# First scores inside the projection of the band's values, and half of the last additions of x on TensorE

## The chip, the cores and the metric

The program runs on the eight cores of one Trainium2 chip at once. Each core works on its own share of one layer, with no exchange between them while it runs. The metric is the device time of the slowest core, in microseconds (us). The engines are TensorE (PE, matrix products into PSUM), VectorE (DVE), ScalarE (ACT), GpSimd (POOL) and SyncE (SP), which here issues the DMAs.

## The reference, cut to what matters

One layer of an encoder trunk, width 1024, for a prompt of 2048 rows and eight short streams of 16 new rows each. Eight heads ("group A", the forgetting attention) see all earlier keys; eight heads ("group B", the band) see nine chunks of 64 keys.

```python
def trunk_layer(x, ...):
    h = rmsnorm(x, norm_mix_pre)
    qa, ka, va, logf, qb, kb, vb = project_in(h, w_in, b_forget)   # one product, split by columns
    oa = fox_fn(qa, ka, va, logf)      # scores + (C[t] - C[s]), softmax, times values; C = cumsum(logf)
    ob = band_fn(qb, kb, vb)           # scores + relative bias in the band, softmax, times values
    mix = concat(rmsnorm(oa), rmsnorm(ob)) @ w_out
    x = x + rmsnorm(mix, norm_mix_post)
    h = rmsnorm(x, norm_ffn_pre)
    ff = (silu(h @ w_gate) * (h @ w_up)) @ w_down
    return x + rmsnorm(ff, norm_ffn_post)
```

## The kernel before, in words

Every product is made of three passes: each operand is split in a high part (a copy in the engine's reduced float form) and a low part (what is left), and high x high, low x high and high x low are added in PSUM. ACT makes the high parts (`split_high`, `w_high`, `first_high`, `high_fox`), DVE the low ones (`split_low`, `w_low`, `first_low`, `low_fox`).

The program has three stages, and every engine ends a stage at a common barrier (the branch rows in an engine's order).

- `front` projects. Tiles come in a fixed list: keys and values of A, queries, keys of the band, and last seven tiles of the band's values (`vb` 0 to 6, 24 products each, L78 to L80). ACT evicts a tile (L559) and SP stores it (L282). Beside them DVE sums the logarithms of the forget gates (`key_sums`, `cache_sums`, L717 to L730). SP stores those sums to HBM as `mid_neg_c` (L301, `rows_out`), then loads the first key pieces (L924, `attention_in`) and the sums again, spread over the partitions, as the bias of a job (`load_bias`, L944).
- `attend` runs 18 jobs by a list written out ahead (`attend_order`). A job is a block of 128 queries of two heads in groups of up to four key tiles. A group goes score on PE (L1301, 6 products, with L1307 on a diagonal) to PSUM; bias and running minimum on DVE (L1597); exponentials of a whole job on ACT (L1453); turn on PE (L1350, transposes); copies of the turned tile by ACT and DVE (L1464, L1608); product with the values on PE (L1386). Scores run two jobs ahead of turns. At the stage's end ACT and DVE also prepare the first operands of the next stage, at places in the list that constants name (`HIGH_AT`, `LOW_HALF_AT`, `FIRST_AT`, `FIRST_LOW_AT`).
- `tail` does the output projection, the gate and up products (L1956 to L1958, 22 units, of which the first two alternate over the parts of the input), the down products (L1994 to L1996), and the last normalisation. At the very end DVE multiplies y by the row factor and adds x in five parts (L2257, L2259, `OUT_PARTS`), and SP stores each part (L1869).

`N` below is the number of jobs, and the list's places are pairs (job, group). The weights of the last projection (`w_high`, `w_low`) are split one unit ahead of their use; `SPLIT_AFTER` says after which of the eight output columns which unit follows.

## Time and profile before

| what | us |
|---|---|
| median of two runs | 716.13 (715.99 to 716.27) |
| the profiled execution | 718.26 |
| its slowest core, span (core 4) | 716.1 |
| the other cores' spans | 704.8 to 714.8 |
| PE busy on core 4 | 662.4 (92%) |
| DVE, ACT, POOL busy | 375.0, 307.0, 24.7 |

The profile is of core 4. The stage of attention begins on PE at 321.65 and the tail at 467.33, counted from the span's start.

### The profile page before, as it was taken

Reading aid. Unit: us, or ns where it says so; the run is one execution under the profiler, and the core shown is the slowest. Engines: PE = TensorE matmul, PEld = TensorE weight load, DVE = VectorE, ACT = ScalarE, POOL = GpSimd, SP = SyncE. Lnnn points to the kernel's source line nnn. Section 1 sums busy time; section 2 is a strip of 40 time slices with the busy share of each in tenths; the row PEclk is TensorE's granted clock in tenths of the full one; section 3 lists DMA queues with packets and bytes.
Section 4 is the critical chain, followed back from the end, with each engine's and each line's share of the span. In section 5 each row is a group of like instructions: output and inputs, shape, how many; then the busy total and the mean of one; then the engine's idle time right before and its main releaser. Section 6 shows DMA issues by size and latency. Waiting matters only on the chain. (4 is left out here: it accounts for less than half of the span.)

```text
span 716.1 us, 14008 instructions; the slowest of 8 cores (704.8 to 716.1 us)
## 1 busy us (share of the span) xinstructions
PE 662.4 (92%) x5853; PEld 614.1 (86%) x5853; DVE 375.0 (52%) x706; ACT 307.0 (43%) x504; POOL 24.7 (3%) x56
## 2 busy tenths in 40 slices
PE   3999999999999998997998888878999999999994
PEld 3999899899999998865886766677999999999994
DVE  3582450531305325419887565876767666646323
ACT  5561422331113310224985764855555444454320
POOL 1100000010000000004002000000000000000000
PEclk9999999999999999998999998999899999999998
DMA  8720532141313631696688745556146545636201
GB/s 254 265 87 30 175 73 94 58 147 54 105 52 117 200 104 38 162 291 185 195 224 169 201 135 181 207 182 235 59 152 221 180 173 173 223 144 243 81 1 63
DMA packets 48007, 106.28 MB, mean 148 GB/s; under 512 B 9552, under 2 KB 27616, under 8 KB 41520
## 3 DMA queue, kind: packets, MB, share of 16 engines
q1 hardware_dynamic: 47944, 105.38, 46.3%
q8 instruction: 47, 0.77, 0.4%
q14 instruction: 16, 0.13, 0.1%
HBM read 90.89 MB, written 14.48 MB: 147 GB/s over the span
## 5 line engine op out<-in xcount | busy, mean ns | idle before, releaser
L78 PE MATMUL frt_pp<-frt_xh,kept_split 128*128 128x264 f32 (+3 forms) x352 | 109.5, 311 | 11.8 <-DVE frt_xl L673 11.4
L80 PE MATMUL frt_pp<-frt_xh,kept_slab 128*128 128x264 f32 (+3 forms) x352 | 108.0, 307 | 0.0
L79 PE MATMUL frt_pp<-frt_xl,kept_split 128*128 128x264 f32 (+3 forms) x352 | 107.9, 307 | 0.0
L78 PE MATMUL frt_pp<-frt_wv_hi,frt_xh 128*128 128x260 f32 (+3 forms) x328 | 99.7, 304 | 1.9 <-DVE frt_wv_lo L679 1.9
L79 PE MATMUL frt_pp<-frt_wv_lo,frt_xh 128*128 128x260 f32 (+3 forms) x328 | 98.9, 302 | 0.0
L80 PE MATMUL frt_pp<-frt_wv_hi,frt_xl 128*128 128x260 f32 (+3 forms) x328 | 98.8, 301 | 0.0
L78 PEld LDWEIGHTS frt_pp<-frt_xh,kept_split 128*128 128x128 f32 x352 | 67.3, 191 | 14.8 <-issue 11.4
L2124 DVE TENSOR_TENSOR tail_wl<-kept_rows,tail_wh 128x2048 fp32r<-128x2048 f32 (+1 forms) x22 | 54.4, 2473 | 38.3 <-ACT tail_wh L2009 38.3
L665 DVE SCALAR_TENSOR_TENSOR kept_more<-frt_pp,frt_rrow 128x512 f32<-128x512 f32 (+3 forms) x32 | 19.1, 598 | 101.5 <-PE frt_pp L80 101.3
L79 PEld LDWEIGHTS frt_pp<-frt_xl,kept_split 128*128 128x128 f32 x352 | 67.6, 192 | 2.9
L80 PEld LDWEIGHTS frt_pp<-frt_xh,kept_slab 128*128 128x128 f32 x352 | 67.4, 192 | 3.0
L78 PEld LDWEIGHTS frt_pp<-frt_wv_hi,frt_xh 128*128 128x128 f32 (+1 forms) x328 | 59.5, 181 | 5.8 <-issue 2.2
L79 PEld LDWEIGHTS frt_pp<-frt_wv_lo,frt_xh 128*128 128x128 f32 (+1 forms) x328 | 59.4, 181 | 3.7
L80 PEld LDWEIGHTS frt_pp<-frt_wv_hi,frt_xl 128*128 128x128 f32 (+1 forms) x328 | 59.5, 181 | 3.6
L1464 ACT ACTIVATE att_pts<-att_pt 128x512 f32<-128x512 f32 (+3 forms) x77 | 37.5, 522 | 39.0 <-PE att_pt L1350 38.9
L1958 PE MATMUL tail_pg<-kept_odd_high,tail_wl 128*128 128x272 f32 x176 | 51.8, 294 | 0.0
L2009 ACT ACTIVATE tail_wh<-kept_rows 128x2048 fp32r<-128x2048 f32 (+1 forms) x22 | 45.3, 2058 | 14.3 <-PE tail_pg L1958 14.3
L1958 PE MATMUL tail_pg<-tail_hh,tail_wl 128*128 128x272 f32 x176 | 50.8, 288 | 0.0
L1453 ACT ACTIVATE att_sx<-att_sx,att_nm 128x640 f32<-128x640 f32 (+4 forms) x34 | 46.2, 1364 | 3.7 <-DVE att_nm L1597 3.7
L555 ACT ACTIVATE kept_more<-frt_pp,kept_more 128x8 f32<-128x8 f32 (+1 forms) x17 | 4.6, 269 | 100.8 <-PE frt_pp L80 100.8
L1386 PE MATMUL att_po<-att_pts,kept_values 128*64 128x128 f32 x656 | 43.3, 285 | 0.4 <-ACT att_pts L1464 0.4
L1350 PEld LDWEIGHTS att_pt<-kept_eye,att_sx 64*128 64x128 f32 x656 | 25.2, 141 | 21.5 <-ACT att_pts L1464 12.7
(332 smaller groups left out, 1543.4 us busy)
## 6 DMA issues: line engine op xcount, KB each, us to landing
kept_rows<-in_w_gu SPq DMA_DIRECT2D x15, 1024.0 KB, 5.0
kept_raw<-in_w_slab SPq DMA_DIRECT2D x24, 512.0 KB, 5.1
kept_rows<-mid_neg_c SPq DMA_DIRECT2D x8, 1024.0 KB, 10.7
kept_rows<-in_x_ctx SPq DMA_DIRECT2D x7, 1024.0 KB, 8.7
kept_raw<-in_w_gu SPq DMA_DIRECT2D x7, 1024.0 KB, 4.8
kept_rows<-in_w_dn SPq DMA_DIRECT2D x5, 1408.0 KB, 6.0
kept_raw<-in_w_dn SPq DMA_DIRECT2D x3, 1408.0 KB, 6.3
out_va<-kept_more SPq DMA_DIRECT2D x16, 256.0 KB, 2.2
```

The costliest lines, as they stand in the source:

```text
L78: nc.tensor.matmul(out, a_hi(k), b_hi(k), start=(k == 0), stop=False, skip_group_check=True)
L79: nc.tensor.matmul(out, a_hi(k), b_lo(k), start=False, stop=False, skip_group_check=True)
L80: last = nc.tensor.matmul(out, a_lo(k), b_hi(k), start=False, stop=(k == kk - 1), skip_group_check=True)
L555: nc.scalar.activation(fcol[0:rows, c, :], pp[e % NPP][0:rows, 1, w - H:w], ACT.Copy, scale=rcol[0:rows, c:c + 1]).then_inc(s_fe, 1)
L665: nc.vector.scalar_tensor_tensor(so[e % NSO][:, 0:halves * w].rearrange("p (h w) -> p h w", h=halves), pp[e % NPP][:, 0:halves, 0:w], SCAL ...
L1350: last = nc.tensor.transpose(pt[x][:, to:to + 64], sx[n % NSX][r, e, c:c + P], eye[r, r])
L1386: last = nc.tensor.matmul(po[n % 2][r, 0:P], vv[u][:, kt - (0 if fox(p) else BT0), r], pts[G % NPT][:, e, j, :], start=(g == 0 and j == 0) ...
L1453: nc.scalar.activation(sx[n % NSX][:, e, :w], sx[n % NSX][:, e, :w], ACT.Exp, bias=nm[n % NSX][:, e:e + 1], scale=-1.0, accum_out=sums[n % ...
L1464: nc.scalar.activation(pts[G % NPT][:, :, 0:k, 64 * x:64 * x + 64], pt[x][:].rearrange("p (e j q) -> p e j q", e=2, q=64)[:, :, 0:k, :], A ...
L1958: last = nc.tensor.matmul(out, l_wt[:, a, k, :], hh[k], start=False, stop=(k == KD - 1), skip_group_check=True)
L2009: nc.scalar.activation(split(q)[0][:, 0:cols], raw[q % NR][:, 0:cols], ACT.Copy).then_inc(s_wh, 1)
L2124: nc.vector.tensor_tensor(split(q)[1][:, 0:cols], raw[q % NR][:, 0:cols], f32(split(q)[0][:, 0:cols]), ALU.subtract).then_inc(s_wl, 1)
```

## The change

Three edits.

**Early scores.** The scores of jobs 0 and 1 (eight groups) move out of the attention's list. PE makes them inside `front`, two groups behind each of the tiles `vb` 2 to 5 (`early_score`), in PSUM banks that the projection leaves free; DVE adds the bias behind its sums; ACT raises job 0 behind the eviction of `vb` 4 and job 1 behind that of `vb` 5 (`early_exps`). The key pieces are loaded and split earlier for it, and the bias of job 0 is loaded as soon as the sums are stored, on which SP now waits.

**Order around the output projection.** `HIGH_AT`, `LOW_HALF_AT`, `FIRST_AT` and `FIRST_LOW_AT` move one place later, one split moves into the tail, and unit 2 of the output weights is split ahead of `rescaled_high` and `rescaled_low`. The first two units of gate and up start with the two products that need the high half of h (`s_hh`) before the one that needs the low half (`s_hl`).

**The end.** Four parts in place of five. For tiles 4 to 7 DVE only multiplies; PE adds x and y with the identity in PSUM, and ACT copies the sums out.

```diff
+        EARLY = {2: [(0, 0), (0, 1)], 3: [(0, 2), (0, 3)], 4: [(1, 0), (1, 1)], 5: [(1, 2), (1, 3)]}
+        S = [[pp[0][:, 1, :], pp[1][:, 1, :]], [pp[2][:, 1, :], plf[:]]]
...
                     sp.wait_ge(s_scan, 3)
-                    sp.dma_start(neg_c, ncp).then_inc(s_out, 16)
-                    sp.wait_ge(s_cs, 3)
-                    sp.dma_start(t["csum"], css).then_inc(s_out, 16)
+                    sp.dma_start(neg_c, ncp).then_inc(l_neg, 16)
+                    sp.wait_ge(s_out, 16)
+                    sp.wait_ge(s_cs, 1)
+                    sp.wait_ge(l_neg, 16)
                     load_bias(sp, neg_c, kept, 0)
+                    sp.wait_ge(s_cs, 3)
+                    sp.dma_start(t["csum"], css).then_inc(s_out, 16)
...
+                def early_score(n, g):
...
+                    pe.wait_ge(kept.piece_low, 2 + tiles[-1] // 4)
+                    if k >= 2:
+                        pe.wait_ge(kept.biased, 2 * (k - 1))
+                    keys = [kept.split[:, x * SEQ + c0:x * SEQ + c0 + w] for x in range(2)]
+                    for x, (a, b) in enumerate(((kept.q_high, keys[0]), (kept.q_high, keys[1]), (kept.q_low, keys[0]))):
+                        for e in range(2):
+                            r = slice(64 * e, 64 * e + 64)
+                            last = nc.tensor.matmul(S[e][k % 2][:, :w], a[r, q], b[r, :], start=(x == 0), stop=(x == 2 and not diag),
+                                                    skip_group_check=True)
...
+                def early_exps(n):
...
+                        act.wait_ge(kept.biased, 2 * (S0[n + 1] - 1) + e + 1)
+                        nc.scalar.activation(kept.sx[n][:, e, :w], kept.sx[n][:, e, :w], ACT.Exp, bias=kept.nm[n][:, e:e + 1], scale=-1.0,
...
-    SCALE_AT, HIGH_AT, LOW_HALF_AT = (NJOB - 2, 0), (NJOB - 2, 0), (NJOB - 2, 1)
+    SCALE_AT, HIGH_AT, LOW_HALF_AT = (NJOB - 2, 0), (NJOB - 2, 1), (NJOB - 1, 0)
...
-        FIRST_AT = {(NJOB - 2, 1): 0, (NJOB - 1, 0): 1, (NJOB - 1, 1): 2}
-        FIRST_LOW_AT = {(NJOB - 1, 0): 0, (NJOB - 1, 1): 1}
+        FIRST_AT = {(NJOB - 1, 0): 0, (NJOB - 1, 1): 1}
+        FIRST_LOW_AT = {(NJOB - 1, 1): 0}
...
-    OUT_PARTS = [slice(0, 2), slice(2, 4), slice(4, 6), slice(6, 7), slice(7, 8)]
+    OUT_PARTS = [slice(4, 6), slice(6, 8), slice(0, 2), slice(2, 4)]
...
-        SPLIT_AFTER = {0: 2, 2: 3, 3: 4, 5: 5}
+        SPLIT_AFTER = {0: 3, 3: 4, 5: 5}
...
                 for k in range(KD):
+                    pe.wait_ge(s_hh, k + 1)
+                    for (_, h_w, l_wt), out, a in units:
+                        nc.tensor.matmul(out, h_w[:, a, k, :], hh[k], start=(k == 0), stop=False, skip_group_check=True)
+                        nc.tensor.matmul(out, l_wt[:, a, k, :], hh[k], start=False, stop=False, skip_group_check=True)
                     pe.wait_ge(s_hl, k + 1)
...
                 totals(2)
+                pe.wait_ge(s_y, KD - POST + 6)
+                for x in range(KD // 2):
+                    nc.tensor.matmul(end_bank(x), kept.eye[:], xo[:, KD // 2 + x, :], start=True, stop=False, skip_group_check=True)
+                for x in range(KD // 2):
+                    pe.wait_ge(s_sc, KD + x // 2 + 1)
+                    nc.tensor.matmul(end_bank(x), kept.eye[:], y[:, KD // 2 + x, :], start=False, stop=True, skip_group_check=True)\
+                        .then_inc(s_end, 1)
...
                 root(2)
+                for x in range(KD // 2):
+                    act.wait_ge(s_end, x + 1)
+                    nc.scalar.activation(y[:, KD // 2 + x, :], end_bank(x), ACT.Copy).then_inc(s_joined, 1)
...
                     nc.vector.tensor_tensor(y[:, part, :], y[:, part, :], wide, ALU.mult).then_inc(s_sc, 1)
+                    if x < 2:
+                        continue
```

On PE, the start of attention stands like this before: the last product of `vb` 6 (L80), the two branches of the barrier, all scores of jobs 0 and 1 (L1301 and L1307), then the first turn (L1350).

```order
L80 MATMUL frt_pp<-frt_wv_hi,frt_xl 16x512
L244 UNCONDITIONAL_BRANCH
L1251 UNCONDITIONAL_BRANCH
L1301 MATMUL att_s<-kept_split,kept_small 128x384 x6
L1301 MATMUL att_s<-kept_split,kept_small 128x512 x18
L1307 MATMUL att_s<-kept_small 128x128 x4
L1301 MATMUL att_s<-kept_split,kept_small 128x512 x24
L1307 MATMUL att_s<-kept_small 128x128 x4
L1350 MATMUL att_pt<-kept_eye,att_sx 128x64 x12
```

After, the first turn (L1411 there) follows the branches at once:

```order
L80 MATMUL frt_pp<-frt_wv_hi,frt_xl 16x512
L249 UNCONDITIONAL_BRANCH
L1314 UNCONDITIONAL_BRANCH
L1411 MATMUL att_pt<-kept_eye,kept_sx 128x64 x12
```

and behind the last product of `vb` 2 stand the first two groups (L505), ahead of the first product of `vb` 3:

```order
L80 MATMUL frt_pp<-frt_wv_hi,frt_xl 128x512
L505 MATMUL frt_pp<-kept_split,kept_small 128x384 x6
L505 MATMUL frt_pp<-kept_split,kept_small 128x512
L505 MATMUL frt_plf<-kept_split,kept_small 128x512
L505 MATMUL frt_pp<-kept_split,kept_small 128x512
L505 MATMUL frt_plf<-kept_split,kept_small 128x512
L505 MATMUL frt_pp<-kept_split,kept_small 128x512
L505 MATMUL frt_plf<-kept_split,kept_small 128x512
L78 MATMUL frt_pp<-frt_wv_hi,frt_xh 128x512
```

What moved: the 56 products of the eight groups left the stage's start for four places between the value tiles. On SP, the stores and loads around the forget sums stand like this before, from the store of `vb` 0 to that of `vb` 2:

```order
L282 DMA out_vb<-kept_more 128x512
L299 DMA out_lfT<-kept_rows 8x272
L301 DMA mid_neg_c<-kept_rows 8x2048
L303 DMA mid_csum<-kept_rows 8x1040
L282 DMA out_vb<-kept_more 128x512
L924 DMA kept_raw<-mid_qT 128x256
L924 DMA kept_raw<-out_ka 128x512 x4
L944 DMA kept_rows<-mid_neg_c 128x2048 x2
L282 DMA out_vb<-kept_more 128x512
```

and like this after, from the last store of the band's keys to those of `vb` 1 and 2:

```order
L287 DMA out_kb<-kept_more 128x528
L986 DMA kept_raw<-mid_qT 128x256
L986 DMA kept_raw<-out_ka 128x512 x4
L287 DMA out_vb<-kept_more 128x512
L312 DMA out_lfT<-kept_rows 8x272
L314 DMA mid_neg_c<-kept_rows 8x2048
L1006 DMA kept_rows<-mid_neg_c 128x2048 x2
L320 DMA mid_csum<-kept_rows 8x1040
L287 DMA out_vb<-kept_more 128x512 x2
```

The piece loads now precede the store of `vb` 0, and the bias of job 0 stands ahead of the stores of the sums and of `vb` 1. On DVE the program ends like this before, multiplications (L2257) and additions (L2259) in turn:

```order
L2257 TENSOR_TENSOR kept_rows<-kept_rows,kept_more 128x544
L2259 TENSOR_TENSOR kept_rows<-kept_rows,tail_xo 128x544
L2257 TENSOR_TENSOR kept_rows<-kept_rows,kept_more 128x544
L2259 TENSOR_TENSOR kept_rows<-kept_rows,tail_xo 128x544
L2257 TENSOR_TENSOR kept_rows<-kept_rows,kept_more 128x544
L2259 TENSOR_TENSOR kept_rows<-kept_rows,tail_xo 128x544
L2257 TENSOR_TENSOR kept_rows<-kept_rows,kept_more 128x272
L2259 TENSOR_TENSOR kept_rows<-kept_rows,tail_xo 128x272
L2257 TENSOR_TENSOR kept_rows<-kept_rows,kept_more 128x272
L2259 TENSOR_TENSOR kept_rows<-kept_rows,tail_xo 128x272
```

and like this after, with four multiplications (L2353) and two additions (L2357) left:

```order
L2353 TENSOR_TENSOR kept_rows<-kept_rows,kept_more 128x544 x3
L2357 TENSOR_TENSOR kept_rows<-kept_rows,tail_xo 128x544
L2353 TENSOR_TENSOR kept_rows<-kept_rows,kept_more 128x544
L2357 TENSOR_TENSOR kept_rows<-kept_rows,tail_xo 128x544
```

What left DVE, PE has as eight products (L2084 with x, L2087 with y) and ACT as four copies (L2210).

## Rows read from the trace of the kernel before

**Rows 1.** Spans and mean granted clock of two cores.

```profile
core 1: 709.0 us, clock 0.983
core 4: 716.1 us, clock 0.976
```

**Rows 2.** PE by time at the start of attention: start us, us, what, [idle before <-releaser].

```profile
321.65 1.49 PE L1301 MATMUL att_s<-kept_split,kept_small 64*128 64x384 f32 x12 [1.53 <-PEq L244]
...
332.60 0.59 PE L1350 MATMUL att_pt<-kept_eye,att_sx 64*128 64x64 f32 x12
...
335.41 0.71 PE L1350 MATMUL att_pt<-kept_eye,att_sx 64*128 64x64 f32 x16 [1.02 <-DVE att_pts L1608]
...
342.71 0.48 PE L1301 MATMUL att_s<-kept_odd_high,att_qh 64*128 64x512 f32 x2
343.03 0.40 PE L1301 MATMUL att_s<-kept_odd_low,att_qh 64*128 64x512 f32 x2
...
343.49 0.33 PE L1307 MATMUL att_s<-kept_small 64*128 64x128 f32 x4
344.37 0.71 PE L1350 MATMUL att_pt<-kept_eye,att_sx 64*128 64x64 f32 x16 [0.55 <-ACT att_pts L1464]
```

**Rows 3.** SP, DVE and ACT by time, same columns, around the last value tiles.

```profile
289.68 0.28 SPq L301 DMA_DIRECT2D mid_neg_c<-kept_rows  x1
...
292.12 0.69 DVE L730 TENSOR_SCALAR kept_rows<-kept_rows 8x1040 f32<-8x1040 f32 x1
...
322.47 0.56 DVE L1597 CUSTOM_DVE_ANT_0 att_sx<-att_s,kept_rows 128x384 f32<-128x384 f32 x1 [11.50 <-PE att_s L1301]
...
329.70 1.89 ACT L1453 ACTIVATE att_sx<-att_sx,att_nm 128x1920 f32<-128x1920 f32 x1
```

**Rows 4.** The bias loads of L944, over the whole span: issue to landing.

```profile
DMA to landing us min/median/max: 7.4/10.7/12.3
```

**Rows 5.** DMA issues: what, count, KB each, median us to landing.

```profile
out_yT<-kept_rows SPq DMA_DIRECT2D x3, 272.0 KB, 2.2
...
out_yT<-kept_rows SPq DMA_DIRECT2D x2, 136.0 KB, 1.8
...
out_va<-kept_more SPq DMA_DIRECT2D x1, 32.0 KB, 1.6
out_vb<-kept_more SPq DMA_DIRECT2D x1, 32.0 KB, 7.5
```

**Rows 6.** Stretches: busy us of each engine, PEclk, DMA share, GB/s.

```profile
503.00:507.00 4.00, 4.00 (x19) 4.00 (x19) 3.90 (x10) 4.00 (x10) 0.00 (x0) 0.50 0.00 0
```

**Rows 7.** The end of attention by time, PE, ACT and DVE.

```profile
459.51 1.75 ACT L1485 ACTIVATE kept_odd_high<-kept_out,kept_g_mix 128x272 fp32r<-128x272 f32 x4
...
460.08 0.55 DVE L1608 COPY att_pts<-att_pt 128x384 f32<-128x384 f32 x1
...
461.69 0.46 PE L1350 MATMUL att_pt<-kept_eye,att_sx 64*128 64x64 f32 x8 [2.13 <-ACT att_pts L1464]
```

**Rows 8.** The start of the gate products by time, ACT and PE.

```profile
501.33 0.52 ACT L2093 ACTIVATE kept_odd_high<-tail_xo,kept_more 128x272 fp32r<-128x272 f32 x1 [1.16 <-DVE tail_xo L2229]
...
502.68 0.56 PE L1956 MATMUL tail_pg<-kept_odd_high,tail_wh 128*128 128x272 f32 x1 [3.50 <-DVE kept_odd_low L2195]
```

**Rows 9.** The chain that ended last, by time, at its end: start us, us, what.

```profile
706.28 0.74 PE tail_psum L1933 x2
...
708.02 0.73 DVE kept_rows L2257
...
708.78 0.72 DVE kept_rows L2259
709.50 0.65 DVE kept_rows L2257
...
713.51 0.44 DVE kept_rows L2259
```

**Rows 10.** PE by time late in attention, on the slowest core: a stream's cached keys.

```profile
437.58 1.94 PE L1268 MATMUL att_s<-kept_rows 128*32 128x512 f32 x8 [1.59 <-DMA kept_rows<-in_cache_bk]
```

More of the change, by code:

```diff
@@ L502, in _ @@
                         turn_lf(4)
+                    if kind == "vb" and i in EARLY:
+                        for n, g in EARLY[i]:
+                            early_score(n, g)
             @block.scalar
@@ L798, in _ @@
                     nc.vector.tensor_tensor(low, piece_raw(kept, x), f32(high), ALU.subtract).then_inc(kept.piece_low, 1)
+                dve.wait_ge(s_tile, TILE_AT["vb", 0, 1] + 1)
+                dve.wait_ge(kept.bias[0], 32)
+                for n in range(2):
+                    for g, tiles in enumerate(job_groups(n)):
+                        k = S0[n] + g
+                        w, c = len(tiles) * P, tiles[0] * P
+                        dve.wait_ge(kept.scored, k + 1)
+                        for e in range(2):
+                            low = kept.nm[n][:, e:e + 1]
+                            if g > 0:
+                                dve.wait_ge(kept.biased, 2 * (k - 1) + e + 1)
+                            nc.vector.tensor_tensor_reduce(kept.sx[n][:, e, c:c + w], S[e][k % 2][:, :w],
+                                                           kept.rows[:, e * SEQ + c:e * SEQ + c + w], -1.0,
+                                                           3.0e38 if g == 0 else low, ALU.add, ALU.min, low).then_inc(kept.biased, 1)
 QB = SEQ // P
@@ L1496, in _ @@
                     split_high(x)
-                for e in range(2):
-                    exps(0, e)
                 for what, n, g in ORDER:
@@ L1749, in __init__ @@
         self.eye = sb("eye", [P, P])
+        with nc.sbuf_tensor("kept_rooms", [P, 4 * SEQ], F32R) as rooms:
+            self.rooms = rooms[:]
+        self.sx = [sb(f"sx{u}", [P, 2, SEQ]) for u in range(2)]
+        self.nm = [sb(f"nm{u}", [P, 2]) for u in range(2)]
+        self.sums = [sb(f"sums{u}", [P, 2]) for u in range(2)]
+        self.scored, self.biased, self.raised = (keep.enter_context(nc.semaphore(f"kept_{x}")) for x in ("scored", "biased", "raised"))
     def halves(self, nc, ctx):
@@ L2018, in last_high @@
                     r_w, h_w, _ = slabs(0)
-                    nc.scalar.activation(h_w[:, 1, KD // 2:, :], r_w[:, 1, KD // 2:, :], ACT.Copy).then_inc(s_wh, 1)
+                    for a in range(2):
+                        nc.scalar.activation(h_w[:, a, KD // 2:, :], r_w[:, a, KD // 2:, :], ACT.Copy).then_inc(s_wh, 1)
                 def rescaled_high():
```

112 lines of the change are left out of this document (74 added, 38 removed).

## The prediction

> **What bounds the kernel now.** I read the spans of the cores first: the slowest core is core 4, with 716.1 us, against 709.0 us on core 1, at nearly one granted clock (0.976 and 0.983) [rows 1]. The metric is core 4's time, so the sum is made on its profile. Then the page's shares: PE is busy 662.4 of 716.1 us. The places to win lie where PE waits, and they are found in its timeline. Three of them bear on this change.
>
> At the start of attention PE begins the scores of jobs 0 and 1 at 321.65 and comes to the first turn only at 332.60, to turn 0 of job 1 at 344.37 [rows 2]. The eleven us ahead of the first turn hold eight groups of scores that PE could make in under seven, but each group waits for DVE's bias pass, and the exponentials of job 0 end at 329.70 + 1.89 = 331.6 [rows 3]. DVE, on the other hand, sat idle for 11.50 us until its first bias pass at 322.47 [rows 3].
>
> At the end of attention PE waits 2.13 us for a copy by ACT, which stood behind the 1.75 us of high parts at 459.51 [rows 7]. Ahead of the gate products PE waits 3.50 us for the first low part of h [rows 8]. And behind the last product the chain is one of small steps, where DVE alone takes 708.02 to 713.95 for ten operations [rows 9].
>
> **Early scores.** The new cost is on PE, in a stretch where PE has no gaps. A group of 512 columns is three pairs, the two halves of a pair beside each other. Pairs follow one another at (343.49 − 343.03)/2 = 0.23 us [rows 2], so a group takes 0.70, one of 384 columns 0.52, and the four small diagonal products of a job's last group between 0.22 (their share of columns) and 0.33 [rows 2]. Eight groups make 0.52 + 7 × 0.70 + 2 × 0.22 = 5.9 us. A change of the products' shape costs something: the first pair behind a turn took 343.03 − 342.71 = 0.32 in place of 0.23 [rows 2], so 0.09 each, and there are eight changes (into the scores and out of them, four times): 0.7. So the projection becomes longer by **6.5 us** (5.8 without that cost, 7.8 with 0.16 a change and the long diagonals).
>
> This is where a page speaks against the change. Rows show 0.09 for a change of shape. The Trainium skill's page "TensorEngine Tiling (Array Packing)", section "Key Properties", says that the engine is drained when the tiling mode changes; with the 0.16 of a drained pair (0.39 of duration less the 0.23) the sum would be 0.6 us worse. I take the pitch of the row.
>
> The gain is at the start of attention, now at 321.65 + 6.5 = 328.1. ACT's exponentials of job 0 stand behind `vb` 4, those of job 1 (1.89 × 2048/1920 = 2.0 us [rows 3], twice) behind `vb` 5; I reckon that they end with the last products of `vb` 6, ahead of the barrier: just hidden. The first turn follows the start by some 0.6 us. From there the old chain is bound by DVE and ACT: turn 1 of job 0 waited 1.02 us for DVE's copy [rows 2], which stood among bias passes of job 1 and low parts of the next pieces, and turn 0 of job 1, 11.8 us behind that of job 0, waited for a copy by ACT [rows 2] that stood behind the exponentials of job 1. Those passes and exponentials are gone from there now; the high and low parts of the pieces of job 2 are still on ACT and DVE, and its scores wait for them. Of the 11.8 us I take off 2.6, for two bias passes (1.4) and the part of the exponentials (1.2) that no turn or score covers: turn 0 at 328.7, turn 0 of job 1 at 337.9. It was 344.37, so the gain at this place is **6.4 us**, net of the cost on PE. If the low parts and copies bind each of the five turns as they did before, it is 3.5 us; if nothing binds but PE, 7.5.
>
> What must hold for it: the pieces come in time, and so does the bias. The pieces are loaded behind the last store of the band's keys, some 12 us earlier, and are split in the two places of ACT behind `vb` 0 and 1; DVE's low parts stand behind its sums, which end at 292.12 + 0.69 = 292.8 [rows 3]. Six low parts of at most 0.7 us end by 297. The value tiles end 24 × 0.23 = 5.6 us apart and the last at 320.1 (1.53 ahead of 321.65 [rows 2]), so the first early group, behind `vb` 2, is due at 297.8. The bias of job 0 is new to the path. Its sums are stored at 289.68 [rows 3]; SP now waits for that store's landing, which the profile doesn't show. Small stores landed after 1.6 and 7.5 us [rows 5]; I take 2 to 3 us, nearer to the first since its neighbours move little just then. So the bias is issued at 292.3 and lands after 7.4 to 12.3 us [rows 4], at 299.7 to 304.6. PE needs no bias for its first two groups; the third, behind `vb` 3 at about 304.8, waits for the first two bias passes, of 0.56 us [rows 3]. Up to 303.6 a landing costs nothing, at 304.6 one to two us. Behind that wait on SP stand the stores of the summed rows and of `vb` 1, which nobody needs soon. The Trainium skill's page "DMA: Bandwidth & Descriptors", section "Anatomy of one DMA — SWDGE (gpsimd) path", gives a DMA that GpSimd issues a fixed cost of some 2.0 us; by it, as an estimate, the bias would be issued at 292.0. This bias serves jobs 0 and 1. The next, of jobs 2 and 3, is issued behind the store of `vb` 5, at about 320.8, and lands at 328.2 to 333.1; the first bias pass of job 2 is due at 331, three us behind the stage's start, so it is in time at the lower end and costs up to two us at the upper.
>
> **Order around the output projection.** With the high parts moved one place later, the copy that PE waited for at 461.69 comes from DVE, which ends its own at 460.08 + 0.55 = 460.6 [rows 7], so PE goes on at 460.7: **1.0 us**. The moved rows come where PE's last groups wait for less. Earlier splitting of unit 2 takes away a wait of PE in the output projection, but the chain there is ACT and DVE splitting units 3, 4 and 5 one behind the other and ends where it did: nothing, between −0.5 and +0.5. The gate products start on the first high part, at 501.33 + 0.52 = 501.85, not at 502.68 [rows 8]: **0.8 us**. From there PE is full to the end of the gate. At 0.50 of the granted clock after the wait [rows 6] a part of this may be lost: PE comes earlier, and its clock rises as much earlier, so I keep it.
>
> **The end.** DVE has four multiplications and two additions left, of two tiles each: 0.73 + 3 × 0.65 + 2 × 0.72 = 4.1 us [rows 9], ending at 708.02 + 4.15 = 712.2 in place of 713.95. The PE additions run beside it: the products of x are ready before, those of y follow the multiplications by an fp32 product of 0.37 us (0.74 for two [rows 9]), or twice that at half the clock, and a copy of 0.4 us. Both are done by 711.5. The last store has 272 KB in place of 136 KB and lands 0.4 us later [rows 5]. Gain 713.95 − 712.2 − 0.4 = 1.3, less some issue time between stores: **1.0 us** (−0.8 if the additions on PE at half clock, and not DVE, end last; 1.3 at best).
>
> **Sum.** 6.4 + 1.0 + 0 + 0.8 + 1.0 = 9.2, rounded to 9.1 us. From the profiled execution's 718.26 that gives 709.2; it lies 2.1 us over the median of the two runs, 716.13, which gives **707.0**. With the terms at their worse ends (3.5, 0.7, −0.5, 0.4, −0.8) 712.8 would come out and with the better ones (7.5, 1.2, 0.5, 0.9, 1.3) 704.7.
>
> **Rivals.**
> - The start stays bound by DVE and ACT. Only 3.5 of the 6.4 us come: 710. For it: the 1.02 us of waiting for DVE [rows 2]. Against: the bias passes of two jobs leave DVE there.
> - A bias lands late, that of jobs 0 and 1 or that of jobs 2 and 3. Then PE stalls inside the projection, where before it had no gaps, or behind the first turns, for 2.5 to 4 us: 709.5 to 711. For it: 12.3 us at the longest [rows 4]. Against: the pieces no longer load beside it.
> - The slowest core's late wait goes. On core 4 PE waits 1.59 us for cached keys of a stream at 437.58 [rows 10], and most of core 4's 7.1 us over core 1 [rows 1] opens there and beside it. If transfers now meet otherwise, some 5.8 us of it can vanish: 701. Or another core meets one, and it is as much worse than forecast: 712.8.
> - Slower: the early groups wait one for the other. Each waits for the bias pass before it; if these waits hold PE up and its granted clock falls to the lower level as in [rows 6] (0.50 behind a wait of 3.50 us), the six value tiles and the groups take twice as long while it lasts. It eats the 9.1 us from 18 us at that level, over half of what lies between 292 and 326: over 716. Against: the value tiles between are 5.6 us of dense work.
> - The change doesn't do what it says: the first turn can't be earlier, since the barrier waits for a late engine, ACT with its exponentials for one. Then only the small terms stay, 713.3.
>
> **How the numbers follow.** Chances: the forecast 0.50 (705 to 709); start bound by DVE and ACT 0.14; bias late 0.12; the slow core's wait gone 0.10, another one 0.10; slower 0.02; no effect 0.02. The range leaves out half of the wait's vanishing (under 702.5), half of the wait elsewhere, and the last two: 702.5 to 712.0. A measurement of this kernel tells about 2% from no change. Faster by over 2% is under 701.8 us: the better part of the vanishing wait, 0.07; slower over 730.5: 0.02 at the most; within, 0.91.
>
> **What would show it.** Eight groups of scores inside the value tiles, with the tiles' starts some 1.6 us further apart at four places and no idle time ahead of a group; the first turn some 0.6 us behind the attention's first branch, at 328 to 329; turn 0 of job 1 near 338; at the end of attention no wait of 2 us for ACT; the first gate product on a high part; six DVE operations at the end, the last near 712 − 8. Wrong would be: PE idle ahead of an early group for a bias pass, the barrier behind ACT's exponentials, or a lower granted clock in the 300s.

## The result, and the profile after

The changed kernel takes 708.35 us (median of 9 executions), the kernel before 716.32 (median of 8) on the same chip: a ratio of 0.9892, interval 0.9878 to 0.9907. By the ratio it is faster by 1.1% (7.7 us); 707.0 was forecast, with a range of 702.5 to 712.0. Some executions were disturbed on one die; the ratios, and the times in the table of the experiments, leave them out.

So the sum was near. Its terms were not, and most of what follows is about that. In the profiled execution the slowest core is again core 4, now 4.0 us over the median of the eight (5.4 before):

```profile
core 0: 699.2 us, clock 0.992
core 1: 702.5 us, clock 0.988
...
core 4: 705.9 us, clock 0.985
```

A profiled execution holds all eight cores, and the cores run the same program. Eight marks, taken from the timelines of each core (the start of the row named, for the first mark its end), cut the span into stages, and the medians over the cores say more than one core's rows:

| stage | before: median (least to most) | after |
|---|---|---|
| end of DVE's eviction of the last key tile to ACT's eviction of value tile 0 | 7.14 (7.12 to 8.69) | 4.98 (all) |
| eviction of value tile 0 to that of tile 6 | 33.45 (33.45 to 33.47) | 40.87 (40.64 to 41.49) |
| that to the first turn | 11.46 (11.42 to 12.44) | 1.47 (1.45 to 1.49) |
| first turn to turn 0 of job 1 | 11.78 (11.37 to 11.90) | 11.36 (9.53 to 13.16) |
| that to the tail's first product | 119.33 (115.61 to 123.77) | 115.42 (113.60 to 117.68) |
| that to the first gate product | 35.33 (35.33 to 35.40) | 35.73 (35.72 to 35.74) |
| that to the last row sum's use by ACT | 203.89 (203.20 to 204.42) | 204.53 (203.79 to 204.91) |
| that to the end of the span | 9.10 (9.08 to 9.13) | 8.82 (8.79 to 8.91) |

The differences add up to −2.2 + 7.4 − 10.0 − 0.4 − 3.9 + 0.4 + 0.6 − 0.3 = −8.4. Each column is one profiled execution. Below, "turn 5" counts the turns of all jobs in PE's order from 0; job 0 has the first four.

**The start of the value tiles.** A row of the kernel before that the prediction did not use (PE by time) shows where the first line of the table comes from: PE waited for a low part of the weights, and in the changed kernel it doesn't.

```profile
280.84 0.47 PE L78 MATMUL frt_pp<-frt_wv_hi,frt_xh 128*128 128x512 f32 x1 [1.91 <-DVE frt_wv_lo L679]
```

**The early scores** on PE by time (L505; turns are L1411, scores of later jobs L1362). They answer to [rows 2]:

```profile
294.40 0.40 PE L80 MATMUL frt_pp<-frt_wv_hi,frt_xl 128*128 128x512 f32 x1
294.73 1.02 PE L505 MATMUL frt_pp<-kept_split,kept_small 64*128 64x384 f32 x7
...
301.95 0.96 PE L505 MATMUL frt_pp<-kept_split,kept_small 64*128 64x512 f32 x6
303.29 0.47 PE L505 MATMUL frt_pp<-kept_split,kept_small 64*128 64x512 f32 x1 [0.38 <-DVE kept_nm L858]
...
326.48 0.58 PE L1411 MATMUL att_pt<-kept_eye,kept_sx 64*128 64x64 f32 x12 [1.53 <-PEq L249]
328.17 0.44 PE L1362 MATMUL att_s<-kept_odd_high,att_qh 64*128 64x384 f32 x2 [1.11 <-DVE kept_odd_low L1584]
...
329.39 0.71 PE L1411 MATMUL att_pt<-kept_eye,kept_sx 64*128 64x64 f32 x16 [0.42 <-ACT att_pts L1526]
...
332.17 1.12 PE L1411 MATMUL att_pt<-kept_eye,kept_sx 64*128 64x64 f32 x16 [0.71 <-DVE att_pts L1668]
...
338.89 0.71 PE L1411 MATMUL att_pt<-kept_eye,kept_sx 64*128 64x64 f32 x16
```

One group waited, by 0.38 us; on three more cores it waited 0.2 to 0.4, on the other four no group did. The turns begin as soon as the barrier lets them. DVE by time waits for both bias loads: 7.21 us of idle time ended by the first, 1.13 by the second.

```profile
300.76 0.56 DVE L858 CUSTOM_DVE_ANT_0 kept_sx<-frt_pp,kept_rows 128x384 f32<-128x384 f32 x1 [7.21 <-DMA kept_rows<-mid_neg_c]
...
330.38 0.56 DVE L1657 CUSTOM_DVE_ANT_0 att_sx<-att_s,kept_rows 128x384 f32<-128x384 f32 x1 [1.13 <-DMA kept_rows<-mid_neg_c]
```

And the granted clock, in stretches of 2 us (the value behind POOL's count), fell to its lower level (0.50, which is 1.2 of 2.4 GHz) on core 4. By these rows it was low for 6.8 us:

```profile
329.00:331.00 2.00, 1.61 (x22) 1.27 (x22) 0.87 (x4) 0.93 (x2) 0.42 (x2) 0.75 0.93 275
331.00:333.00 2.00, 1.29 (x20) 0.86 (x18) 2.00 (x5) 0.00 (x0) 1.86 (x3) 0.50 1.06 286
333.00:335.00 2.00, 2.00 (x16) 1.28 (x14) 1.86 (x6) 1.08 (x2) 1.40 (x5) 0.50 1.00 149
335.00:337.00 2.00, 2.00 (x24) 2.00 (x22) 1.14 (x4) 0.00 (x0) 1.27 (x7) 0.55 0.98 289
```

On core 0, whose second bias came 0.34 us late, it stayed at its upper level in the same place:

```profile
329.00:331.00 2.00, 1.47 (x26) 1.02 (x26) 2.00 (x7) 0.60 (x1) 1.86 (x3) 1.00 0.89 247
331.00:333.00 2.00, 2.00 (x32) 1.59 (x32) 2.00 (x6) 1.08 (x2) 1.43 (x5) 1.00 1.00 232
```

**The end of attention.** The wait of 2.13 us at [rows 7] is one of 0.98:

```profile
450.93 0.46 PE L1411 MATMUL att_pt<-kept_eye,att_sx 64*128 64x64 f32 x8 [0.98 <-ACT att_pts L1526]
```

**The tail.** PE by time: the row sums ahead of the gate, and the first gate product. They answer to [rows 8].

```profile
487.30 1.27 PE L2004 MATMUL tail_psum<-kept_rows,kept_more 128*128 128x272 f32 x2 [4.62 <-DVE kept_rows L2276]
488.37 1.11 PE L2011 MATMUL tail_psum<-kept_more 128*128 128x272 f32 x2
492.30 0.57 PE L2047 MATMUL tail_pg<-kept_odd_high,kept_rooms 128*128 128x272 f32 x1 [2.81 <-ACT kept_odd_high L2185]
```

**The end.** DVE ends at 701.47 + 0.72 = 702.2 (by time; it answers to [rows 9]); SP's four stores run from 700.83, and the span ends at 705.9:

```profile
698.04 2.00 DVE L2353 TENSOR_TENSOR kept_rows<-kept_rows,kept_more 128x544 f32<-128x544 f32 x3 [10.06 <-ACT kept_more L2164]
...
701.47 0.72 DVE L2357 TENSOR_TENSOR kept_rows<-kept_rows,tail_xo 128x544 f32<-128x544 f32 x1
```

```profile
700.83 2.31 SPq L1947 DMA_DIRECT2D out_yT<-kept_rows  x4
```

### The profile page after: what moved, and what is told of

Its sections match the earlier page's. It is cut to its first block and busy times, and to the rows that moved or that the text cites. A ratio compares the mean times of both kernels' runs of the same rounds, so it can differ in the third digit from the quotient of the medians.

```text
span 705.9 us, 14040 instructions; the slowest of 8 cores (698.0 to 705.9 us)
## 1 busy us (share of the span) xinstructions
PE 663.1 (94%) x5869; PEld 613.8 (87%) x5869; DVE 373.8 (53%) x702; ACT 308.9 (44%) x508; POOL 24.6 (3%) x56
## 5 line engine op out<-in xcount | busy, mean ns | idle before, releaser
L2219 DVE TENSOR_TENSOR tail_wl<-kept_rows,kept_rooms 128x2048 fp32r<-128x2048 f32 (+1 forms) x22 | 54.4, 2473 | 39.0 <-ACT kept_rooms L2099 39.0
L78 PE MATMUL frt_pp<-frt_xh,kept_split 128*128 128x264 f32 (+2 forms) x224 | 67.9, 303 | 0.0
L80 PE MATMUL frt_pp<-frt_xh,kept_slab 128*128 128x264 f32 (+2 forms) x224 | 67.4, 301 | 0.0
L79 PE MATMUL frt_pp<-frt_xl,kept_split 128*128 128x264 f32 (+2 forms) x224 | 67.2, 300 | 0.0
L78 PE MATMUL frt_pp<-frt_wv_hi,frt_xh 128*128 128x260 f32 (+3 forms) x184 | 56.9, 309 | 0.0
L80 PE MATMUL frt_pp<-frt_wv_hi,frt_xl 128*128 128x260 f32 (+3 forms) x184 | 56.4, 307 | 0.0
L79 PE MATMUL frt_pp<-frt_wv_lo,frt_xh 128*128 128x260 f32 (+3 forms) x184 | 56.3, 306 | 0.0
L78 PE MATMUL frt_pp<-kept_rooms,kept_split 128*128 128x256 f32 (+1 forms) x128 | 41.6, 325 | 10.6 <-DVE kept_rooms L721 10.2
L2099 ACT ACTIVATE kept_rooms<-kept_rows 128x2048 fp32r<-128x2048 f32 (+1 forms) x22 | 45.2, 2057 | 14.4 <-PE tail_pg L2036 8.9
L2036 PE MATMUL tail_pg<-kept_rooms,tail_wl 128*128 128x272 f32 x160 | 46.3, 289 | 0.0
L80 PEld LDWEIGHTS frt_pp<-frt_xh,kept_slab 128*128 128x128 f32 x224 | 42.1, 188 | 1.5
L78 PE MATMUL frt_pp<-frt_wv_hi,kept_rooms 128*128 128x260 f32 (+1 forms) x144 | 43.0, 299 | 0.0
L79 PE MATMUL frt_pp<-frt_wv_lo,kept_rooms 128*128 128x260 f32 (+1 forms) x144 | 42.5, 295 | 0.0
L80 PE MATMUL frt_pp<-frt_wv_hi,kept_rooms 128*128 128x260 f32 (+1 forms) x144 | 42.5, 295 | 0.0
## 6 DMA issues: line engine op xcount, KB each, us to landing
kept_rows<-mid_neg_c SPq DMA_DIRECT2D x8, 1024.0 KB, 10.3
```

Of the source, the lines that this page charges most:

```text
L78: nc.tensor.matmul(out, a_hi(k), b_hi(k), start=(k == 0), stop=False, skip_group_check=True)
L79: nc.tensor.matmul(out, a_hi(k), b_lo(k), start=False, stop=False, skip_group_check=True)
L80: last = nc.tensor.matmul(out, a_lo(k), b_hi(k), start=False, stop=(k == kk - 1), skip_group_check=True)
L2036: last = nc.tensor.matmul(out, l_wt[:, a, k, :], hh[k], start=False, stop=(k == KD - 1), skip_group_check=True)
L2099: nc.scalar.activation(split(q)[0][:, 0:cols], raw[q % NR][:, 0:cols], ACT.Copy).then_inc(s_wh, 1)
L2219: nc.vector.tensor_tensor(split(q)[1][:, 0:cols], raw[q % NR][:, 0:cols], f32(split(q)[0][:, 0:cols]), ALU.subtract).then_inc(s_wl, 1)
```

## The experiments

Each line of this table is a kernel of its own, timed in turns with the kernel before on one chip. Chips differ: the kernel before takes 716.13 to 717.86 in the table, so across chips the ratios are compared and not the times.

| kernel | us | before on that chip | ratio (interval) |
|---|---|---|---|
| as changed | 707.92 | 716.13 | 0.9892 (0.9878 to 0.9907) |
| splits moved, nothing else | 713.86 | 717.86 | 0.9940 (0.9922 to 0.9959) |
| early scores (and splits) alone | 711.98 | 717.86 | 0.9921 (0.9894 to 0.9948) |
| bias of jobs 2 and 3 sooner | 707.83 | 717.86 | 0.9862 (0.9832 to 0.9893) |
| unit 2 split as before | 708.64 | 717.86 | 0.9878 (0.9842 to 0.9913) |
| end as before | 710.62 | 716.55 | 0.9905 (0.9884 to 0.9926) |
| gate's order as before | 709.5 | 716.55 | 0.9904 (0.9880 to 0.9929) |
| last stores swapped | 708.28 | 716.55 | 0.9892 (0.9867 to 0.9917) |
| three mends together | 707.5 | 716.55 | 0.9875 (0.9862 to 0.9889) |
| a quarter of the cached rows | 705.57 | 716.78 | 0.9844 (0.9818 to 0.9870) |
| the same, bias sooner | 707.15 | 716.78 | 0.9879 (0.9830 to 0.9928) |
| two of the three mends | 707.21 | 717.68 | 0.9863 (0.9837 to 0.9890) |

An interval is 2 to 7 us wide, more than most single edits are worth. So the time decides only for the large ones. The stages decide for the rest, from one profile of each kernel: where no transfer is waited for they repeat to some hundredths of a us.

**1. What opened the start of the value tiles.**

```diff
 (the kernel before)
                     if (kind, b) == ("kb", 0):
                         lf_out(i)
-                    if (kind, b) == ("kb", 1):
                         w_high(20 + i)
-                        if i == 3:
-                            lf_out(4)
+                    if (kind, b, i) == ("kb", 1, 3):
+                        lf_out(4)
...
-                    if (kind, b) == ("kb", 1):
+                    if (kind, b) == ("kb", 0):
                         w_low(20 + i)
```

> The kernel before, with one edit: the last four splits of the band values' weights (units 20 to 23) stand at the keys' block 0 and not at block 1. Theory: they alone took the 2.1 us by which the value tiles begin earlier in the changed kernel (PE waited 1.9 us for a low part there); the first value tile is then evicted 31.0 us behind the last tile ahead of it less what it was before, so 2.1 us earlier against the keys' tiles, and the time is 714.2. Rival: the early key pieces or the early scores made that room; then the wait stays and the time is 716.3.

Measured: the stage is 4.98 us on all eight cores, as in the changed kernel, and PE has no wait there. It was 7.1 on five cores and 8.7 on three, so the move is worth 2.2 to 3.7 us; the time fell by 4.0 us (the interval is 2.9 to 5.6). The theory holds: this move, which stands neither in the list of edits nor in the prediction, gave about half of the whole gain.

**2. The early scores alone**: the changed kernel with all of the order around the output projection, the gate and the end taken back.

```diff
 (the changed kernel)
-        FIRST_AT = {(NJOB - 1, 0): 0, (NJOB - 1, 1): 1}
+        FIRST_AT = {(NJOB - 2, 1): 0, (NJOB - 1, 0): 1, (NJOB - 1, 1): 2}
...
-        SPLIT_AFTER = {0: 3, 3: 4, 5: 5}
+        SPLIT_AFTER = {0: 2, 2: 3, 3: 4, 5: 5}
...
-    OUT_PARTS = [slice(4, 6), slice(6, 8), slice(0, 2), slice(2, 4)]
+    OUT_PARTS = [slice(0, 2), slice(2, 4), slice(4, 6), slice(6, 7), slice(7, 8)]
```

> The changed kernel with the order around the output projection, the gate's order and the end as before: early scores (and the moved splits) alone. Theory, from the stages of the two traces: front 2.1 us less and 7.4 more, then 10.0 us less between the last value tile and the first turn: about 5 to 6 us at turn 0 of job 1, the end of attention and the last steps as before, 710.5 (709.3 to 711.8). If the gate products are 0.7 us slower because of where their operands now lie, gate to last sum is 204.5 here too; if because of the new order, 203.9. Rival: the other edits carry the gain; then 713 or more.

Measured: 711.98, 0.2 over the upper end of what was expected, and below the rival's 713. Beside the kernel with only the splits moved (713.86, same chip) the scores gave 1.9 us. The stage from the first gate product to the last row sum is 204.93 in the middle and 203.82 at the least, though the gate's order is that of before: its extra 0.6 us don't come from the order. What is left is where the operands lie, since the change also puts two of the tail's high weight buffers and half of the halves of h into a room (`kept_rooms`) that the first stage's inputs use before; the list of edits leaves that out (run 11).

**3. The second bias, sooner.**

```diff
 (the changed kernel)
+                    if i == 4:
+                        sp.wait_ge(s_out, 32)
+                        load_bias(sp, neg_c, kept, 1)
...
-                    if i == 5:
-                        sp.wait_ge(s_out, 32)
-                        load_bias(sp, neg_c, kept, 1)
```

> The changed kernel with the bias of jobs 2 and 3 issued behind the store of value tile 4 and not 5. Theory: on four cores it came 1 to 2.7 us late, and PE's waits there brought the clock to its lower level for some 7 us; turn 0 of job 0 to turn 0 of job 1 takes 12.4 to 13.2 us there and 9.5 to 10.3 on the others. With the bias there it takes 9.5 to 10.3 on all eight and the time falls by about 1.5, to 706.8. Rival: the clock falls because of the barrier and the copies; then several cores stay over 12 and the time is 708.4.

Measured: first turn to turn 0 of job 1 takes 9.2 to 10.3 us on seven cores and 10.8 on one; none is at 12 any more. So much of the theory holds. One part of it is wrong, as the clock shows on core 4 of this kernel:

```profile
329.00:331.00 2.00, 2.00 (x28) 1.59 (x25) 2.00 (x5) 0.60 (x1) 1.30 (x5) 0.54 1.24 283
331.00:333.00 2.00, 2.00 (x20) 1.29 (x18) 1.83 (x6) 1.08 (x2) 1.32 (x8) 0.61 0.83 71
333.00:335.00 2.00, 2.00 (x44) 1.83 (x42) 1.21 (x4) 0.00 (x0) 1.70 (x5) 1.00 0.86 157
```

It still falls 3.6 us behind the first turn, with no bias to wait for: what comes before it are the barrier (1.53 us) and the waits for a low part by DVE (1.1) and a copy by ACT (0.4). So the late bias does not bring the clock down; it goes with a longer time at the lower level. By these rows the clock is back after 3.4 us, and so it is on four more cores of this kernel; in the changed kernel it was low for 6.8 us on each of the four cores with the late bias. One core here is an exception: there it fell 0.8 us behind the first turn and stayed low for 6.8 us without a late bias. On cores whose clock never fell the stretch takes 9.2 to 10.0 in the two kernels, where it fell and no bias was late 9.95 to 10.3 (10.8 on the exception), with the late bias 12.4 to 13.2.

Whether the time followed can't be told: the ratio is 0.9862 beside 0.9892 of the changed kernel, lower by about what was expected, but the intervals overlap. The median of the middle core over the executions speaks against a gain: 703.5, while run 4, on the same chip and without the sooner bias, has 702.9, and run 4's own edit is worth 0.55 us, so that the two are equal. In this profile the stretch of turns 37 to 41, where the second stream's cached keys come in, takes 12.6 us in the middle, against 9.0 in the changed kernel; on core 4, 14.2 against 12.1. PE by time on core 4, this kernel first and then the changed one, shows what is waited for there:

```profile
429.27 1.93 PE L1331 MATMUL att_s<-kept_rows 128*32 128x512 f32 x8 [2.17 <-DMA kept_rows<-in_cache_bk]
```

```profile
428.89 1.91 PE L1331 MATMUL att_s<-kept_rows 128*32 128x512 f32 x8 [1.44 <-DMA kept_rows<-in_cache_bk]
```

The wait is longer here. That led to runs 9 and 10.

**4. Unit 2 of the output weights, as before.**

```diff
 (the changed kernel)
-        SPLIT_AFTER = {0: 3, 3: 4, 5: 5}
+        SPLIT_AFTER = {0: 2, 2: 3, 3: 4, 5: 5}
...
                 band_factor()
-                w_high(2)
...
                 rescale()
-                w_low(2)
```

> The changed kernel with unit 2 of the output weights split where it was before. Theory: in the changed kernel PE ends the output projection early and then waits 4.6 us for the accumulations; its clock falls and the two pairs of fp32 row sums take 2.3 us in place of 1.3. As before, PE waits 2.7 us earlier and 0.5 us there, the pairs take 1.3, the stage from tail to gate 34.7 in place of 35.7, the time is 707.4. Rival: the wait before the gate alone sets that clock; the stage stays 35.7 and the time 708.4.

Measured, PE by time on core 4:

```profile
472.92 0.39 PE L1988 MATMUL tail_pg<-kept_odd_high,kept_rooms 128*128 128x272 f32 x1 [2.74 <-DVE tail_wl L2218]
...
487.25 0.73 PE L2004 MATMUL tail_psum<-kept_rows,kept_more 128*128 128x272 f32 x2 [0.48 <-DVE kept_rows L2275]
487.81 0.62 PE L2011 MATMUL tail_psum<-kept_more 128*128 128x272 f32 x2
```

PE waits earlier, and 0.48 us where it waited 4.62; the two pairs take 0.73 and 0.62 and not 1.27 and 1.11. The granted clock in the 2 us in which both pairs begin, first in the changed kernel and then here:

```profile
487.00:489.00 2.00, 1.70 (x4) 1.17 (x4) 0.25 (x1) 0.48 (x2) 0.00 (x0) 0.50 0.77 233
```

```profile
487.00:489.00 2.00, 1.18 (x4) 0.68 (x4) 0.20 (x1) 0.99 (x4) 0.00 (x0) 1.00 0.90 238
```

The rival is refuted, the mechanism holds. The size was half of what was expected: the stage is 35.18, not 34.7, because the changed order had made the chain of DVE and ACT 0.4 us shorter (30.7 us from the tail's first product to the first row sum, 31.2 here). In the time, 708.64, it can't be seen.

**5. The end as before**, by taking back the edits of `OUT_PARTS`, the additions on PE and ACT's copies.

> The changed kernel with the end as before: DVE multiplies and adds all five parts, no additions on PE. Theory: in the traces the last row sum to the end of the span takes 9.10 us before and 8.82 after, though DVE ends 1.8 us sooner, because the four stores of 272 KB now leave within 1.8 us and the last one ends 3.2 us behind its issue and not 2.2; so this kernel is slower than the changed one by 0.3 only, 708.3 to 708.7. Rival, the forecast's term: the end is worth 1.0, and this gives 709.2.

Measured: the last row sum to the end takes 9.1 us, as before the change. The time, 710.62, is 2.3 over that of the swapped stores beside it, but the executions of this kernel lie between 707.6 and 711.2; that says nothing on 0.3 us. The stage decides: 0.3.

**6. The gate's order as before** (each part of the input waits for its low half).

> The changed kernel with the gate's first two units in the order of before (each part waits for its low half). Theory: the gate starts 0.8 us later and its clock rises 0.3 us later in the work, so the tail-to-gate stage is 36.5 in place of 35.7, gate to last sum 204.2 to 204.8 as it was, the time 709.0. Rival: the lower clock after the wait eats the earlier start, since PE then starts with a lower clock sooner; then the time is 708.2.

Measured: tail to gate 36.41 in place of 35.73, and the rest unchanged (204.09 to 205.08). So this edit is worth 0.7 us, close to the forecast's 0.8. The time of 709.5 agrees, from three executions.

**7. The last two stores swapped.**

```diff
-                for x in (2, 0, 3, 1):
+                for x in (2, 0, 1, 3):
```

> The changed kernel with the last two stores swapped on SP: the part joined on PE, ready 0.8 us sooner, goes ahead of the part that DVE adds last. Theory 1: the last store waits in SP's order; its issue moves from 5.58 to 5.2 us behind the last sum, and the end from 8.8 to 8.4, time 707.8. Theory 2: the bytes of four stores within two us set the end; issue moves but the end stays within 0.15 of 8.8, time 708.2.

Measured: SP's four issues take 1.98 us from the first and not 2.31, and the end does not move. On core 4 the stores begin at 698.52 and the span ends 5.0 us later; in the changed kernel they begin at 700.83, and the end is 5.0 us later too (5.0 to 5.2 over the cores of both).

```profile
698.52 1.98 SPq L1947 DMA_DIRECT2D out_yT<-kept_rows  x4
```

Theory 1 is refuted: an earlier last issue does not bring the end forward. From the first store on the four need 5.0 us in both kernels, as theory 2 has it; that it is their bytes is not shown. What the end gained on DVE it lost because the first store left 1.3 us later than before (3.77 us behind the last row sum, before 2.49).

**8. Three mends together**: runs 3 and 4, and the end's parts in turn, so that the first store leaves after 3.13 us.

```diff
-    OUT_PARTS = [slice(4, 6), slice(6, 8), slice(0, 2), slice(2, 4)]
+    OUT_PARTS = [slice(4, 6), slice(0, 2), slice(6, 8), slice(2, 4)]
...
-                    if x < 2:
+                    if x % 2 == 0:
                         continue
```

> The changed kernel with the bias of jobs 2 and 3 issued behind value tile 4, unit 2 of the output weights split where it was before, and the end's parts in turn (one for PE, one for DVE), so that the first store leaves some 0.7 us sooner. Sum of the stages: 0 to 2.5 at the start of attention, 0.55 in the output projection, 0.2 to 0.4 at the end: 706.0 to 707.5. Rival: what the start of attention gives is given back at the streams' cached keys, as when the bias alone came sooner; then only the last two terms stay, 707.4 to 708.

Measured: the stages came as summed (10.3 us at the start of attention on all eight cores, 35.17 from tail to gate, 8.6 at the end), and the time is 707.5, where the two ranges meet. The stage from turn 0 of job 1 to the tail is 117.75, against 115.42: in this one profile what the start gave is gone again, as the rival has it.

**9 and 10. Is it the cached keys that take it back?** In both kernels the second stream loads a quarter of its cached keys and values, and the rest of its products run on what the room held before; so that part of the output isn't computed.

```diff
-                        sp.dma_start(kr[x % 2], keys[b][:, :, h * 512:(h + 1) * 512]).then_inc(l_k[x % 2], 16)
+                        have = CH if x < 2 else 1
+                        sp.dma_start(kr[x % 2][:, 0:have, :], keys[b][:, 0:have, h * 512:(h + 1) * 512]).then_inc(l_k[x % 2], 16)
...
```

> The changed kernel with a quarter of the band's cached keys and values loaded for the second stream (the other three quarters of its products run on what the room held; that part of the result is left out). Theory: PE's wait for those keys late in attention (turns 37 to 41, 8.3 us at the least and up to 12 to 14 on some cores) is their transfer, longer when cores of one die ask for it at once; with a quarter it is 8.3 to 8.9 on all eight cores, and the time falls by 1.5 to 3, to 705.0 to 706.5. Rival: the stretch is bound by something else (the pieces behind it, DVE); then it stays and so does the time.

Measured: turns 37 to 41 take 8.3 to 9.2 us on all eight cores, and the ratio is 0.9844 against 0.9892 of the changed kernel, with intervals that do not meet. So what makes this stretch longer than 8.3 us is for the most part the transfer; the time rests on three executions.

> The same with the bias of jobs 2 and 3 issued behind value tile 4. Theory: the bias alone gave 1.2 us (median core) to 2.6 us (four cores) at the start of attention, and the streams' transfers took it back, since the cores came to them more in step. With the transfer cut, the gain remains: the median core and the time are 1.0 to 2.0 below the kernel beside it. Rival: it is given back elsewhere, at turns 16 to 37, or chance hid it; then the two kernels are equal within 0.5.

Measured: 0.9879 (0.9830 to 0.9928) against 0.9844, the middle core 701.2 over the executions against 701.0. No gain shows, as the rival has it. Nor can this kernel be told from the changed one by its ratio, though its transfer is cut too, so the time of run 9 is not repeated here. The two profiles say otherwise. The start of attention is 9.8 to 10.3 on all cores, against 10.2 to 15.3, and turns 16 to 41 take 62.7 us in the middle against 62.2, so that most of the gain stays. With the whole transfer, turns 16 to 41 took 67.2 and 65.4 in the two kernels whose second bias comes in time (runs 3 and 8), and 62.7 to 64.0 in the changed kernel and the seven others of this study that keep its start of attention. One profile each speaks for the theory that cores which start more evenly meet at their transfers; the timed executions do not bear it out. Whether the gain was taken back, and by what, stays open. What is shown is that the stretch of turns 16 to 41 differs from core to core by more than this gain, 61.2 to 65.3 us in the changed kernel; the wait for cached keys is at most 1.7 us of it, the rest is not put down to a cause.

**11. Operands in another room**: two of the low weight buffers of the tail in place of two of the high ones in the shared room of run 2.

> The changed kernel with two of the tail's high weight buffers in a room of their own, as before, and two low weight buffers in the shared room instead. From gate to last sum the changed kernel takes 203.8 us at the least (204.5 in the middle), before 203.2 (203.9); with the gate's order as before it stays long, so the operands' place is suspected. If the place of the high weights matters it is 203.2 (203.9) here; if the place of the halves of h, 203.8 (204.5).

Measured in one profile: 203.77 at the least, 204.15 in the middle. The least is that of the changed kernel; the middle decides nothing, as it lies anywhere from 204.0 to 205.1 in the kernels that share the changed kernel's places. A sharper measure is the time from the third gate unit's first product to the first down product, twenty units: 120.6 us on every core of the kernel before and of run 1, 121.2 on every core of the changed kernel, of run 2 and of this one. Apart from the first of them, a unit takes 6.04 us on average and 6.01 before. So it is not the order, nor the high weights' place by itself. As low weights took their place in the shared room, a cost of any weights there is not ruled out, and no run moves the halves of h alone; the cause stays open.

**12. Two of the three mends**, without the sooner bias.

> The changed kernel with unit 2 of the output weights split where it was before and the end's parts in turn, the bias left where the change has it. Sum of the stages that do not vary: 0.55 and 0.22 less than the changed kernel, so a ratio to the kernel before of 0.988 and about 707.6. If the sooner bias of the version with all three was worth something in the time, this one is slower than that one (0.9875); if it was given back, equal or a little faster.

Measured: 0.9863 (0.9837 to 0.9890), 707.21. Equal to the version with all three within the intervals. None of the versions with a mend (runs 3, 4, 7, 8 and 12) can be told from the changed kernel by its time; the stages say that two of the mends are worth 0.55 and 0.2 us.

## Why the prediction came out as it did, step by step

That the sum came near is luck in good part: its errors cancelled.

- **The cost on PE: 6.5 forecast, 7.4 measured** (7.9 on core 4). On the four cores where no early group waited it is 7.2. The products by the sum are 1.22, 1.62, 1.40 and 1.62 at the four places, 5.9 together; that leaves 1.3 us for eight changes of shape, 0.17 each where the row's pitch had given 0.09. This is the term that was mis-sized. The row had the longer pitch behind the first pair and not the one ahead of it, which is longer too: 294.73 − 294.40 = 0.33 us on core 4, in place of 0.23. The Trainium skill's rule in "TensorEngine Tiling (Array Packing)", section "Key Properties", that a change of tiling mode drains the engine, fits that: with the 0.16 of a drained pair the sum would have been 7.1. On core 4 the tiles moved apart by 1.62, 2.62, 1.76 and 1.86; against the cores without a wait the 0.38 us of waiting at the second place cost 0.67. PE idle for a bias pass was one of the prediction's signs of being wrong. The wait came though the bias was in time by the forecast: used at 300.76, with 303.6 as the limit. The group was there at 301.95 and not at 304.8, since the stages ahead of it had become shorter. SP issued the bias 2.2 us behind the end of the issue of the store it waits for (287.96 to 290.17), where 2 to 3 were taken. (The bound of 7.8 doesn't follow from its terms, which give 7.4.)
- **No term for the moved splits: it was 2.2 to 3.7 us.** The step that failed is the reading of the change: the move of the last four splits stands in the code but in no term, and the prediction took the projection for a stretch where PE has no gaps, while 1.91 us of waiting for `frt_wv_lo` stood in PE's timeline. Run 1 shows it.
- **First turn to turn 0 of job 1: 9.2 forecast, 11.4 measured.** Two cores come near 9.2 (9.5 and 10.0), where the clock held; so do two of run 3 (9.2). On two others it fell (10.3), and on four it fell and the bias of jobs 2 and 3 was 1.1 to 2.7 us late (12.4 to 13.2). The prediction priced that late bias at up to two us, and at 2.5 to 4 as a rival with 0.12, with its cause right. It has no price for the clock here: the stretch is 2.1 to 2.9 us longer with the late bias than where the clock fell without one. A lower clock was another of its signs of being wrong; in the kernel before it fell at this place too, on six cores, for 3.4 us.
- **The gain at turn 0 of job 1: 6.4 forecast, 5.5 measured** on core 4 (344.37 to 338.89). Of these 2.2 belong to the splits, and 0.9 to what lies ahead of the last key tile, which ends at 278.70 and not 279.56; why is not shown. The early scores proper gave 2.4 there. (The lower bound of 3.5 doesn't follow either: with the old 11.8 us behind the first turn it is 344.37 − 328.7 − 11.8 = 3.9.)
- **The end of attention: 1.0 forecast.** From turn 47 to the tail it was 10.6 at the least before and is 9.6 on every core now. Before, four cores took 11.6 or more, and that too is gone, so the median fell by 1.5. In run 2, where this order is taken back, it is 10.6 at the least again.
- **Between them**, turns 4 to 16 take 29.35 and turns 41 to 47 13.42 in both kernels on almost every core. The rest of the 3.9 us of that stage lies in turns 16 to 41, in one profile each: 64.9 in the middle before, 63.0 after. The rival of the vanishing wait came in part: core 4's stretch from turn 37 to 41 went from 14.1 to 12.1 us. That the change caused it is not shown; turns 16 to 41 take anywhere from 62.2 to 67.2 us in the middle over the runs.
- **Output projection and gate: a gain of 0 and 0.8 forecast, a loss of 0.4 measured.** The gate's order gave 0.7 (run 6). The earlier split of unit 2 made PE end early and wait 4.62 us; its clock fell and the row sums took 1.0 us more (run 4). The step that failed is "ends where it did: nothing": the wait moved to just ahead of short PE steps, and they ran at the lower clock. The rest, some 0.5 us, goes with the split that moved into the tail; that is inferred from the stages of runs 2, 4 and 6, not shown by itself.
- **From the gate to the last row sum: no term, a loss of 0.6 measured** (run 11).
- **The end: 1.0 forecast, 0.3 measured.** DVE's 4.15 us came as summed. What failed is the store: 0.4 us for its size was added, but the last store ends 3.2 us behind its issue where it was 2.1. The four stores within two us need 5.0 us from the first (run 7).

In the sum, terms that were too large (the early scores by 3 to 4 us, tail and end by 2.5) met two that were missing (the splits, 2.2 to 3.7, and shorter stretches late in attention, some 2 to 2.5).

## What to carry to other kernels

Before costing the idea of a change, go through each instruction that it moves and look whether PE waited for it before: the largest single gain here was a moved split that nobody spoke of. A wait can cost more than its idle time when short PE work follows it, as that work may run at the lower clock: 1.0 us more behind the 4.62 us of this case. So it matters where a wait stands, also when its sum is the same. At the end of a kernel, look at when the first store leaves, and not only at the last computation.

## What the runs showed of the hardware

- With the same waits ahead of it, the granted clock fell on six of eight cores of the changed kernel at the start of attention and held on two; it was low for 3.4 us on the two where no bias was late, for 6.8 on the four where PE's work then waited for the late bias.
- A change between products of full height and half-height pairs cost PE 0.17 us (1.3 us over eight changes), not the 0.09 that the pitch behind one change suggested.
- Four stores of 272 KB took 5.0 us on core 4 from the first issue to the end, whether their issues took 1.98 or 2.31 us; in run 8, with the issues spread over 2.9 us, 5.5.
- Twenty gate units took 121.2 us and not 120.6, on every core, in the kernels with some of their operands in another place in SBUF; which operand does it is open.
